# A hybrid decoder layer on 8 cores: dt turned four steps later, and weight blocks in DRAM with a row pitch of 8704 bytes

**Profiler page.** How to read it: one execution, slowest core, us unless ns; L and a number is a source line. 1 busy time by engine, 2 the same in 40 slices (tenths; PEclk the granted TensorE clock), 3 DMA queues, 4 the chain that set the end, 5 groups by cost and what they waited for, 6 DMA issues and landing times.

```text
span 1010.2 us, 13724 instructions; the slowest of 8 cores (1003.7 to 1010.2 us)
## 1 busy us (share of the span) xinstructions
PE 832.0 (82%) x5638; PEld 429.3 (42%) x5638; DVE 297.9 (29%) x594; ACT 241.3 (24%) x378; POOL 289.5 (29%) x456
## 2 busy tenths in 40 slices
PE   8799999999999999999989658666666666666664
PEld 6577666666666666666643112111111111111111
DVE  4741545454634164545434040000000000000012
ACT  4133344344424243445231011000000000000000
POOL 2235252625352425252520012222222222200001
PEclk9999999999999999999999989999999999999998
DMA  9999999999999999999999999999999999999997
GB/s 284 339 322 307 331 341 345 330 337 338 337 325 327 341 341 331 339 339 338 316 333 341 341 330 344 343 335 337 345 342 318 348 344 340 332 336 333 324 341 283
DMA packets 47662, 335.86 MB, mean 332 GB/s; under 512 B 5296, under 2 KB 6384, under 8 KB 8048
## 3 DMA queue, kind: packets, MB, share of 16 engines
q1 hardware_dynamic: 47312, 333.92, 98.0%
q10 hardware_dynamic: 288, 1.06, 0.4%
HBM read 329.90 MB, written 5.06 MB: 332 GB/s over the span
## 4 chain that ended last, share of the span: by engine, by line
PE 52%; DMA 43%; DVE 3%; SPq 1%; issue 1%; ACT 0%; DVEq 0%; ACTq 0%
DMA w_raw<-in_weights 43%; PE acc L681 24%; PE grp L692 8%; PE grp L693 7%; PE grp L694 7%; PE turned L713 2%; PE ssd L800 1%; PE ssd L770 1%; PE ssd L790 1%; DVE x L1083 1%; PE ssd L737 0%; DVE w_low L997 0%; SPq L589 0%; PE ssd L762 0%; DVE dt_steps L1027 0%
## 5 line engine op out<-in xcount | busy, mean ns | idle before, releaser
L681 PE MATMUL acc<-w_raw,x 128*36 128x512 f32 (+1 forms) x704 | 170.8, 601 | 91.2 <-DMA w_raw<-in_weights 86.8
L692 PE MATMUL grp<-x_pack,w_high 128*128 128x258 f32 x640 | 186.2, 291 | 1.8 <-DVE w_low L997 1.8
L693 PE MATMUL grp<-x_pack,w_high 128*128 128x258 f32 x640 | 182.3, 285 | 0.0
L694 PE MATMUL grp<-x_pack,w_low 128*128 128x258 f32 x640 | 180.4, 282 | 0.0
L1318 POOL TENSOR_TENSOR w_low<-w_raw,w_high 128x384 fp32r<-128x384 f32 x81 | 108.9, 1354 | 228.1 <-ACT w_high L848 228.1
L681 PE MATMUL acc<-w_raw,x_back 128*50 128x512 f32 x704 | 164.3, 601 | 0.0
L692 PEld LDWEIGHTS grp<-x_pack,w_high 128*128 128x128 f32 x640 | 120.7, 189 | 29.7 <-issue 24.8
L681 PE MATMUL acc<-w_raw,hidden 128*36 128x512 f32 x344 | 84.7, 599 | 47.4 <-DMA w_raw<-in_weights 47.4
L681 PEld LDWEIGHTS acc<-w_raw,x 128*36 128x36 f32 x704 | 34.5, 114 | 209.2 <-DMA w_raw<-in_weights 158.3
L694 PEld LDWEIGHTS grp<-x_pack,w_low 128*128 128x128 f32 x640 | 122.4, 191 | 0.0
L693 PEld LDWEIGHTS grp<-x_pack,w_high 128*128 128x128 f32 x640 | 121.6, 190 | 0.0
(11 more groups left out here) (210 smaller groups left out, 726.5 us busy)
## 6 DMA issues: line engine op xcount, KB each, us to landing
w_raw<-in_weights SPq DMA_DIRECT2D x306, 1024.0 KB, 15.6
w_raw<-in_weights SPq DMA_DIRECT2D x3, 768.0 KB, 23.3
state_s<-in_state SPq DMA_DIRECT2D x1, 2048.0 KB, 17.3
out_ssm_p<-state_p SPq DMA_DIRECT2D x1, 2048.0 KB, 22.4
out_ssm_s<-state_s SPq DMA_DIRECT2D x1, 2048.0 KB, 23.6
x_raw<-in_x ACTq DMA_DIRECT2D x2, 516.0 KB, 9.6
x_raw<-in_x SPq DMA_DIRECT2D x2, 516.0 KB, 11.2
w_raw<-in_weights SPq DMA_DIRECT2D x2, 512.0 KB, 13.8
```

What stands on the lines that cost most here:

```text
L681: ins = pe.matmul(acc_of(n)[at:at + slab_tokens(n), 0:cols], standing(kind, i, k), raw[:, place_of(s), j * cols:(j + 1) * cols], start=k < ...
L692: pe.matmul(out, whi[:, SPLITS[s] % HIGHS, c], x_pack[:, k, 0, :], start=first, stop=False)
L693: pe.matmul(out, whi[:, SPLITS[s] % HIGHS, c], x_pack[:, k, 1, :], start=False, stop=False)
L694: ins = pe.matmul(out, wlo[:, place_of(s), c], x_pack[:, k, 0, :], start=False, stop=last)
```

**Starting point.**

- median of 3 runs: 1009.93 us
- profiled execution: 1012.07 us
- span of its slowest core: 1010.2 us (cores: 1003.7 to 1010.2 us)
- mean granted clock of TensorE on the cores: 0.982 to 0.992
- busy TensorE / VectorE / ScalarE / GpSimd: 82% / 29% / 24% / 29%
- read from HBM, written: 329.90 MB, 5.06 MB
- mean rate over the span: 332 GB/s
- chain that ended last: TensorE 52%, DMA 43%, VectorE 3%
- loads of 1024 KB: 306, median 15.6 us from issue to landing

**Reference program.**

```python
D_MODEL, D_INNER, N_HEADS, N_GROUPS, D_STATE, D_FF = 2048, 4096, 64, 8, 128, 5504

def layer(x, s_ssm, s_conv, s_pool, s_ffn, start_pos, lw):
    proj = x @ w_in                                   # 2048 x 16448
    z, xbc, dt_raw, pool_in, gate_raw = jnp.split(proj, IN_SPLITS, axis=-1)
    xbc, new_conv = causal_dwconv(xbc, s_conv, conv_w, conv_b)
    xbc = jax.nn.silu(xbc)
    xs, bm, cm = jnp.split(xbc, (D_INNER, D_INNER + N_GROUPS * D_STATE), axis=-1)
    dt = jax.nn.softplus(dt_raw + dt_bias)            # (tokens, 64 heads)
    a = -jnp.exp(a_log)
    y, new_ssm = ssd_scan(xs, dt, a, bm, cm, s_ssm)   # uses cumsum(dt * a) over the tokens of a chunk
    y = y + d_skip[:, None] * xs
    y = gated_rmsnorm(y.reshape(bsz, l, D_INNER), z, norm_w)
    y_a = y @ w_br                                    # 4096 x 2048
    y_b, new_pool = pool_mix(pool_in, s_pool, start_pos, w_pool, pool_scale)
    g_a, g_b = jnp.split(jax.nn.sigmoid(gate_raw + b_gate), 2, axis=-1)
    mix = (g_a * y_a + g_b * y_b) @ w_out             # 2048 x 2048
    x1 = layer_norm(ALPHA * x + mix, ln1_g, ln1_b)
    h, new_ffn = causal_dwconv(x1 @ w_up, s_ffn, fconv_w, fconv_b)     # 2048 x 11008
    hg, hv = jnp.split(h, 2, axis=-1)
    x2 = layer_norm(ALPHA * x1 + (jax.nn.silu(hg) * hv) @ w_down, ln2_g, ln2_b)   # 5504 x 2048
    return x2, new_ssm, new_conv, new_pool, new_ffn
```

**Modification.** The stages `dt_turned`, `dt_per_token`, `dt_sums`, `decay_to_end` and `dt_per_channel` are hung behind steps 16, 17, 22, 23 and 24 instead of 12, 13, 18, 19 and 20. The array of weights in DRAM becomes `(N_SLOTS, 128, 2176)` instead of `(N_SLOTS, 128, 2048)`; the last 128 columns of each row are never read. `SLOT // cols` keeps its values (4 for 512 columns, 8 for 256), so blocks, steps and loads stay as they are.

```diff
-SLOT = 2048
+BLOCK = 2048
+SLOT = BLOCK + 128
 STEP = 1024
...
     _, _, k_tiles, cols = SLABS[n]
-    return min(SLOT, (k_tiles - part * (SLOT // cols)) * cols)
+    return min(BLOCK, (k_tiles - part * (SLOT // cols)) * cols)
...
 AFTER_START = dict(
     x_to_back=2, dt_bias=4, dt_exponentials=5, dt_ratio=6, dt_series=6, dt_series_end=9, dt_steps=9, fold_rows=13,
-    conv_rows=14, dt_turned=12, dt_per_token=13, dt_sums=18, decay_to_end=19, dt_per_channel=20,
+    conv_rows=14, dt_turned=16, dt_per_token=17, dt_sums=22, decay_to_end=23, dt_per_channel=24,
     place_pool_rows=14)
```

**Forecast.** The prediction took the transfer of the weights to bound the kernel. From 1009.9 us it took 1.5 us for the later turning and 1 us for the pitch, giving 1007.4 us, with 997 to 1012 us in 8 of 10 cases.

**Effect.** Change in run time: -0.4%.

The changed kernel takes 1007.06 us (median of 12 runs) against 1009.92 us for the kernel before on the same chip (12 runs): a ratio of 0.996, 95% interval 0.9947 to 0.9973. It is faster by 0.3 to 0.5%.

The account below looks back on a forecast made before the run.

Parts of the forecast that it names:

- the pitch: Weight loads: new addresses may gain nothing (single likeliest) or 1% (a fair chance); booked as 1 us with the later turning.
- the later turning of dt: At TensorE's 3.86 us stand for dt_by_tile: four more steps in front let the vector chain finish; 1.5 us counted.
- What bounds the kernel: Whole kernel: weight transfer bounds it, queue 1 keeping the DMA engines 98% busy; TensorE is full from 100 to 500 us.
- two conditions: Packets at 338 GB/s: if the DMA engines hold them, the pitch gives nothing; if the memory does, it gains.
- The bound of "about 2 to 3%": Weight loads: most the pitch can gain if memory holds packets, from slices at 344 and 348 GB/s against mean 332.
- The rival for slower: Loads over some 990 us: 512-byte gaps break the unbroken megabyte, 335 instead of 338 GB/s, 1017 us; slower chance 0.15.
- The slow early loads: From 50 to 100 us: loads at 320 and 306 GB/s lose 3.6 us, the most the later turning can give back.

**Why the prediction was right in its total and wrong in its parts.**

**The main cause is the pitch of the rows.** With the pitch alone, and dt where it was, the kernel took 1013.01 us where the kernel before took 1019.32 on that chip, ratio 0.9941 (0.9927 to 0.9955). With the later turning alone it took 1019.10 us, ratio 0.9994 (0.998 to 1.0008). On the chip of the first result the whole change gave 1007.06 against 1009.92 us.

**The total held, and its two parts did not make it.** 1007.4 us was forecast with a range of 997 to 1012 us, and faster by over 0.3% had a chance of 0.42, just under that of no change (0.43). Of the forecast gain of 2.5 us, 1.5 us stood for the later turning of dt and 1 us for the pitch. In the runs with one part alone the pitch gave 3.8 and 6.3 us, and the later turning 0.6 us on the chip where it was timed on all cores, with an interval that holds zero. So the pitch was put much too low, and that the sum still came out right is in part luck.

**What bounds the kernel: right.** The forecast said that the transfer of the weights sets the time, TensorE being full only until 500 us. From the first matmul on `mix` (about 547 us) to the last on `hidden` (about 992 us) the loads set the pace, and that distance is where the gain lies: 446.9 us before and 442.9 us after, as the mean of the eight cores, with the same packets and bytes. All eight cores moved 338 to 340 GB/s from 600 to 950 us before (mean 338.6) and 340 each after; 1.4/338.6 of 445 us is 1.8 us, and whole GB/s are too coarse for more. On one other chip this stretch was 444.0 us with the pitch alone and 448.5 us with the later turning alone (four cores), and on a slower chip 445.8 us and 451.5 us (eight cores).

**The pitch: mis-sized.** The step was "I take nothing as the single likeliest effect and 1% as a fair chance", booked as 1 us. It is worth 0.6% on one chip, 6.3 us, and 0.4% on cores 0 to 3 of another, 3.8 us, plus or minus 1.2. The forecast gave two conditions: if the DMA engines hold a packet at 338 GB/s the pitch gives nothing, and if the memory does it gains. Only addresses changed, and the same engines then moved the same packets faster, so the engines weren't at a limit of their own that no address moves. That it is the memory which answers faster, and not something in how an engine handles addresses, is likely and wasn't isolated. The cores ran at 338 to 340 GB/s with all eight loading. The Trainium skill's page "HBM Reference", section "Specifications (TRN2)", gives two cores that share a memory about 358 GB/s each. The measured rate is some 5% under that, which fits a memory near its limit but doesn't show one. The bound of "about 2 to 3%" was misread too: slices of 344 and 348 GB/s are 3.6 and 4.8% above the mean of 332 that was named; 2 to 3% come out against 338 GB/s.

**The rival for slower fell.** It said that the gap breaks up an unbroken megabyte and costs 1%. The gap is what gains: with rows 16384 bytes apart, half of each unread, cores 0 to 3 took 1005.5 us where before took 1009.4 (3.8 us less, plus or minus 1.5), as much as with 8704 bytes (3.8, plus or minus 1.2). With rows contiguous and only the blocks moved apart by the same distance as in the change, the stretch in which loads set the pace took 446.9 us on cores 0 to 3, against 448.5 us with the blocks unmoved and the later turning, and 444 us with rows 16384 bytes apart. So the distance between the blocks explains the smaller part of it at most. Why contiguous rows are the slower layout wasn't shown. That sixteen engines meet in the same part of the memory with rows 8192 bytes apart is a guess, and a plain form of it, in which any power of two is bad, is refuted by the 16384 bytes. The Trainium skill's page "DMA: Bandwidth & Descriptors", section "Latency and other measured facts", reports rates falling at row pitches of 512 KiB and more that are powers of two, and advises a padded pitch or contiguous tiles. The rows here are far closer together, so it may be another effect. Of the two remedies the padded pitch was the better one here, by 0.6% on one chip and 0.4% on cores 0 to 3 of another.

**The later turning of dt: the wait was passed on, not removed.** The step was "with four more steps of TensorE's work in front, the vector chain is done when its turn comes", and "I count 1.5 us". The first half is true: TensorE no longer stands for dt_by_tile. But VectorE does its work in order, and the low halves of the weights for the next split steps stand behind the dt chain; TensorE waited 1.35 to 2.82 us for those instead of 3.44 to 3.87 us for dt. That stand shrank by 1.4 us, a stand for ScalarE some 11 us later grew by 0.6 us, and the clock of TensorE from 45 to 60 us rose from 0.875 to 0.93 as the mean of the cores. How much reached the end isn't settled. The kernel with the later turning alone was 0.2 us faster than before by the medians and 0.6 us by the ratio 0.9994, whose interval runs from 2.0 us less to 0.8 us more; the mean span of its cores was 1.1 us shorter, plus or minus 0.9. On cores 0 to 3 of another chip it was 2.7 us shorter, plus or minus 1.3. So the 1.5 us aren't refuted as a size; what failed is the step that the vector chain would be out of the way.

**The slow early loads: misread in size, not in kind.** The forecast took the 320 and 306 GB/s from 50 to 100 us as 3.6 us lost behind the stand. They belonged mostly to one core, the only one whose clock was at 0.77 from 45 to 60 us, where the other seven were at 0.89. Those seven read 338 to 351 and 320 to 334 GB/s, behind stands of 3.4 to 3.9 us like its own. As means of the eight cores the stretches were 339.4 and 323.0 GB/s; by the forecast's own sum against 337 that is 25 x 14/337 = 1.0 us lost, and 0.7 us with 327.8 GB/s after the change. So in these traces the change gave back 0.3 us there, not 1.5. But a late TensorE does delay loads. On the slower chip the eight cores moved 324.4 GB/s from 45 to 100 us with the pitch alone and 335.6 with the later turning alone.

**A longer stand is paid; what a shorter one pays isn't shown.** With dt turned two steps earlier the stand grew by 1.7 us, the clock of TensorE from 45 to 60 us fell from 0.875 to 0.79, and the kernel took 3.4 us more (1013.86 against 1010.46 us, interval 2.5 to 5.2 us). From 45 to 100 us its cores moved 318.8 GB/s where the changed kernel on the same chip moved 331.5. My explanation, argued and not isolated, is the ring of eight places: a load can only be issued when TensorE has freed a place, so when TensorE is late the loads can't run on. Whether the way back pays as much can't be said: the later turning's 0.6 us has an interval of 2.0 us less to 0.8 us more.

**What to carry to other kernels.**

Where, as here, all cores stream weights and the DMA share is 1.0, the layout in DRAM is a term of its own: 512 unused bytes after each 8192-byte row gave 0.4 to 0.6% with no other change, so try it early, and on more than one chip. A wait removed from one engine is worth what the next thing in the feeding engine's order leaves of it; look at what stands behind the chain there before booking it. Read a rate from several cores before calling its dips a loss.

**What was not expected of the hardware.**

- Rows 8192 bytes apart, in unbroken blocks of 1 MB, load more slowly than rows 8704 or 16384 bytes apart. The stretch from the first matmul on `mix` to the last on `hidden` took 446.9 against 442.9 us before and after the change; on cores 0 to 3 of another chip it took 446.9 and 448.5 us with contiguous rows and 444.0 us with rows 16384 bytes apart.
- Chips differ by more than the change is worth: the kernel before took 1010.46 us on one and 1019.32 us on another. On the second, contiguous rows loaded at 335 to 337 GB/s from 600 to 950 us, where 338 and 339 GB/s were read on the first, and it gained more from the pitch than a third chip did (6.3 against 3.8 us).
- TensorE's clock answers to a stand of a few microseconds: after 3.7 us of standing it was 0.89 of full speed over 45 to 60 us on seven of eight cores and 0.77 on the eighth, after 5.4 us 0.77 to 0.83 on all eight. Full speed is 2.4 GHz and the lower level 1.2 GHz, so a part of these 15 us ran at half speed, and it cost nearly as much as the longer stand itself (1.3 and 1.7 us). The length of the stand alone doesn't settle it: in the changed kernel timed again, cores that stood 2.7 to 2.8 us were at 1.00, 0.89 and 0.77.
